# Down projection of a decoder step: a unit's lo weights in one GpSimd operation instead of four

### Which function is being tuned?

```python
D_MODEL = 1024
D_FF = 4 * D_MODEL
def sq_relu_mlp(h, w_up, w_down):
    return jnp.square(jax.nn.relu(h @ w_up)) @ w_down
...
        x = x + g2[:, None, :] * sq_relu_mlp(h, w_up[i], w_down[i])   # twice, i = 0 and 1
```

### What does the change do?

The lo part of a unit's weights was written in four operations, one for each 128 output columns (`mp`), each over 4 x 128 columns and each adding 1 to `d_wlo`. Now one operation writes all 4 x 512 columns and adds 4 (`KH`) at its end. The waits on `d_wlo` are unchanged.

```diff
                         pool.wait_ge(*past(d_whi, v + 1))
-                        for mp in range(KH):
-                            c = slice(mp * P, (mp + 1) * P)
-                            pool.tensor_tensor(dlo[v % 3][:, :, c], src[:, :, c], dhi[v % 3][:, :, c],
-                                               ALU.subtract).then_inc(d_wlo, 1)
+                        pool.tensor_tensor(dlo[v % 3][:], src[:], dhi[v % 3][:], ALU.subtract).then_inc(d_wlo, KH)
```

### What did one profiled run look like?

The page is one execution under the profiler, slowest core; times in us unless marked ns, Lnnn a source line. Parts: engine busy times, 40 slices in busy tenths (PEclk is TensorE's granted clock), DMA queues, the critical chain, the costliest instruction groups (busy, mean ns, idle before and its releaser), DMA issues. The chain is left out here.

```text
span 2285.8 us, 38835 instructions
## 1 busy us (share of the span) xinstructions
PE 2093.7 (92%) x15370; PEld 1919.2 (84%) x15370; DVE 1370.8 (60%) x2155; ACT 1049.6 (46%) x1577; POOL 1046.3 (46%) x693
## 2 busy tenths in 40 slices
PE   5998999779989599999999999685999999999987
PEld 4886489445569599999999999685999999999986
DVE  1524789877541765555565558648655555655596
ACT  4313667746542555455533332265555455333324
POOL 4110011337746254455475557322554455655563
PEclk8998999879999799999999999797999999999997
DMA  8454474500032344444544343203434446443332
GB/s 297 160 159 128 128 229 159 185 20 1 1 113 84 122 146 141 151 156 143 207 169 151 130 153 114 85 4 118 166 134 139 151 151 217 154 157 141 133 138 91
DMA packets 236081, 309.98 MB, mean 136 GB/s; under 512 B 19789, under 2 KB 174653, under 8 KB 228213
## 3 DMA queue, kind: packets, MB, share of 16 engines
q1 hardware_dynamic: 229245, 293.07, 37.8%
q10 hardware_dynamic: 4160, 8.65, 1.0%
q0 software_dynamic: 2496, 5.77, 0.9%
HBM read 225.06 MB, written 80.84 MB: 134 GB/s over the span
## 5 line engine op out<-in xcount | busy, mean ns | idle before, releaser
L2394 PE MATMUL pair<-ohi,rhi 128*128 128x264 f32 x1792 | 516.1, 288 | 41.2 <-DVE olo L2511 40.0
L2394 PE MATMUL pair<-ohi,dhi 128*128 128x264 f32 x1792 | 513.4, 286 | 25.6 <-issue 23.4
L2394 PE MATMUL pair<-ohi,rlo 128*128 128x264 f32 x1792 | 514.2, 287 | 0.0
L2394 PE MATMUL pair<-olo,rhi 128*128 128x264 f32 x1792 | 513.5, 287 | 0.0
L2394 PE MATMUL pair<-ohi,dlo 128*128 128x264 f32 x1792 | 511.6, 286 | 0.0
L2394 PE MATMUL pair<-olo,dhi 128*128 128x264 f32 x1792 | 510.9, 285 | 0.0
L2368 POOL TENSOR_TENSOR rlo<-r,rhi 128x512 fp32r<-128x512 f32 x224 | 337.5, 1540 | 357.0 <-DVE r L2480 342.1
L2394 PEld LDWEIGHTS pair<-ohi,rhi 128*128 128x128 f32 x1792 | 342.1, 191 | 42.7 <-issue 42.6
L2394 PEld LDWEIGHTS pair<-ohi,dhi 128*128 128x128 f32 x1792 | 339.5, 189 | 27.7 <-issue 27.7
L2376 POOL TENSOR_TENSOR dlo<-raw_a,dhi 128x512 fp32r<-128x512 f32 x160 | 283.5, 1803 | 157.5 <-ACT dhi L2289 157.2
L2394 PEld LDWEIGHTS pair<-ohi,rlo 128*128 128x128 f32 x1792 | 342.6, 191 | 0.0
(11 more groups left out here) (342 smaller groups left out, 3629.8 us busy)
## 6 DMA issues: line engine op xcount, KB each, us to landing
hid_spill<-sp SPq DMA_DIRECT2D x224, 264.0 KB, 2.3
o<-hid_spill SPq DMA_DIRECT2D x56, 1056.0 KB, 5.0
r<-in_w_up_dram SPq DMA_DIRECT2D x128, 256.0 KB, 3.3
raw_a<-in_w_down_dram SPq DMA_DIRECT2D x32, 1024.0 KB, 5.3
mraw_i<-in_w_mod_dram SPq DMA_DIRECT2D x20, 1024.0 KB, 5.7
mraw_q<-in_w_mod_dram SPq DMA_DIRECT2D x12, 1024.0 KB, 5.0
x_spill<-x SPq DMA_DIRECT2D x16, 528.0 KB, 6.4
x<-x_spill SPq DMA_DIRECT2D x4, 2112.0 KB, 7.5
```

Of the source, the lines that this page charges most:

```text
L2394: last = pe.matmul(out[:, q, 0:HQ], w[:, k, c], b[:, k, q * HQ:(q + 1) * HQ], start=(fresh and k == 0 and w is w_hi and b is b_hi), stop=( ...
```

### How fast was the old version?

| what | value |
|---|---|
| median of 3 runs | 2287.04 us (2286.95 to 2293.18) |
| the profiled execution: time, span | 2287.49 us, 2285.8 us |
| TensorE matmul, VectorE, GpSimd busy | 92%, 60%, 46% of the span |
| `dlo` operations (128 x 512), fastest and median | 1272 ns, 1292 ns; up to 3459 ns |
| down projection of layer 0, matmuls | from 1119.2 us on |
| TensorE busy from 1160 to 1400 us | 240.00 us |
| TensorE, VectorE busy from 1400 to 1437 us | 25.41 us, 36.76 us |

### What was expected?

TensorE was taken as gapless from the down projection's second unit until the last units, where VectorE bounds. Losses of 2 us (start) and 5 us (end) per layer made 14, taken as 12: 2299 us, 8 in 10 between 2286 and 2307.

### Faster or slower?

The edit cost 0.58% of the run time.

| | before | after |
|---|---|---|
| median time, 6 runs each | 2287.38 us (2286.83 to 2293.18) | 2302.49 us (2297.18 to 2305.79) |
| ratio, 95% interval | | 1.0058 [1.0045, 1.0072], about 13 us slower |
| profiled execution: time, span | 2287.49 us, 2285.8 us | 2298.3 us, 2296.6 us |
| GpSimd busy | 1046.3 us | 951.3 us |
| VectorE busy | 1370.8 us | 1419.5 us |

GpSimd is busy for 95 us less. Only a part of that is work saved: at the fastest lengths, 1.27 us for 512 columns and 4.60 us for 2048, the 56 units need 56 x (4 x 1.27 - 4.60) = 27 us less, and the rest is time that its operations had spent waiting. VectorE is busy for 49 us more, although its work is the same, and the kernel is slower. The mean granted clock of TensorE is 0.950 in both profiled executions, so the clock doesn't make the difference.

What follows compares the result with a forecast made beforehand.

Steps and rivals of the forecast that it cites:

- The step on the mutual wait: Down projection: VectorE and GpSimd wait for each other's operations; VectorE's wait grows from about 1.3 to up to 4.5 us.
- Its rival: Long GpSimd operation lets VectorE in between its parts, saving 0.7 us per unit at the end: about 2283 us; no separate chance.
- 2.5 and 4.5: Last units of each layer: VectorE's waits per unit in us, with four GpSimd operations and with one.
- The term for the end: Last three or four units of each layer, VectorE the bound: longer waits cost 5 us per layer.
- The term for the start: Third unit: olo ends near 1144.6 instead of 1142.5 us, when TensorE wants it; about 2 us lost per layer.
- The sum: Start and end together: 7 us per layer, 14 in both, taken as 12 since the engines' meeting order may shift.
- In the middle, nothing: Second unit until the last units: TensorE has no gap, weights ready ahead, so the lo part's duration costs nothing.

### Why was the prediction right?

**The main cause.** GpSimd's lo operation and a VectorE operation whose inputs all lie in SBUF do not run side by side: one waits until the other is over. One GpSimd operation of 2048 columns lasts 4.61 us where one of 512 lasts 1.29 us. In the last four units of each layer VectorE is the bound, and waits longer for the long ones: its waits there rose from 10.4 to 15.5 us in layer 0. The stretch of these units, measured from one lo part of the hidden operand (`olo`, made by VectorE) to a later one, grew from 52.80 to 57.86 us there and from 52.76 to 57.84 us in layer 1. With the long operation in those four units alone, and four short ones everywhere else, the kernel was 1.0056 [1.0038, 1.0074] times as long as before, as with the whole change (1.0058 [1.0045, 1.0072]). With it in the other 24 units alone the ratio was 1.0008 [0.9995, 1.0022].

**The step on the mutual wait held.** The prediction read it from VectorE operations that were stretched by about one short GpSimd operation, and said that VectorE would wait up to 4.5 us at a stroke. Measured: additions of 6.76 us against 2.35 us alone, a wait of 4.41 us. Its rival, that VectorE gets in between the parts of a long operation and the kernel takes about 2283 us, falls by the same rows: GpSimd's operation ran on to its end (1403.69 us in the trace) and the addition ended 2.2 us later. The Trainium skill says this on the page "SBUF — State Buffer", section "SBUF: two separate sides": the port pair that the two engines share is an exclusive lock, and a GpSimd operation, or a VectorE operation with two SBUF inputs where the GpSimd operation reads SBUF, holds it for the whole instruction. This trace agrees, with the 6.76 us of an addition of two SBUF operands.

**Why fewer operations cost more, though GpSimd works less.** GpSimd's total for a unit fell from 4 x 1.29 = 5.2 to 4.61 us. But between two short operations VectorE gets a turn, and while the next one runs, VectorE drains PSUM for 0.70 us, which goes on undisturbed. Of most short operations after the first only some 0.37 us was then left as a wait. One long operation had at most one such drain over it. In the unit from 1396 us on, in which each GpSimd operation held VectorE up, the waits rose from 2.22 to 4.41 us, where the prediction had 2.5 and 4.5. Cut into two operations of 1024 columns, the waits of the last units came to 12.7 us and the kernel to a ratio of 1.0021 [1.0007, 1.0034], between the two.

**The term for the end held.** The prediction put 5 us per layer; the last units grew by 5.1 us in each of the two layers.

**The term for the start was too large.** It was put at 2 us per layer: the `olo` of the third unit would have to wait for the long operation, and end near 1144.6 us. It ended at 1144.99, and TensorE waited 1.66 us for it in place of 0.22 us. But the prediction held that TensorE has no gap between the second unit and the last ones, and overlooked 0.76 us of waiting at the fourth unit, which is gone after the change. All of TensorE's waits at the start rose by 0.9 us in layer 0 and by 1.8 us in layer 1, 2.7 us in place of 4. The run with long operations in the first 24 units alone shows 2.6 us of these waits in its trace, and its measured loss of some 2 us fits them.

**The sum.** The terms as measured make 5.1 + 5.1 + 0.9 + 1.8 = 12.9 us; the ratio gives some 13 us, with an interval from 10 to 16. The prediction added up 14 us and took 12, because the order in which the two engines meet might shift. That this deduction about makes up for the start term is luck.

**In the middle, nothing, as forecast.** VectorE's `olo` rose from 2760 to 3643 ns on average between 1160 and 1375 us, and TensorE stayed busy for 215.00 of 215.00 us. VectorE is busy for only 141 of these 215 us, so it has slack. That three weight buffers and four PSUM pairs are what keeps its delays from TensorE is argued; no run changed them.

**The handover is not it.** One operation also hands the first quarter of the weights over later. With four short operations and TensorE made to wait for all four, the ratio was 1.0009 [0.9997, 1.0021], at most some 5 us. A share of this in the small loss at the start isn't excluded.

### What carries over to other kernels?

Before merging operations on GpSimd to save their fixed cost, look at what VectorE does meanwhile: where VectorE is the bound and its operations stretch when GpSimd runs, the length of one GpSimd operation is about the length of one wait. Here short operations, with VectorE work on PSUM between its SBUF operations, left 2.22 us of waits for 5.2 us of GpSimd work in a unit. Where TensorE is the bound and never waits, the same waits cost nothing, so ask the question stage by stage. And since operations that wait count as busy, a fall in GpSimd's busy time is not all work saved: of the 95 us here, some 27 were.

### What did the runs show of the hardware?

GpSimd's subtraction of two fp32 operands took 1.27 us for 512 columns, 2.38 us for 1024 and 4.60 us for 2048 at its fastest: about 2.17 ns per column and 0.16 us fixed. So merging four into one can save GpSimd only 3 x 0.16 = 0.5 us, less than a single long wait that it brings (3.07 to 4.41 us).

A VectorE drain with one operand in PSUM and one in SBUF kept its 0.70 us while GpSimd was in its 2048 columns; only operations with all inputs in SBUF were stretched in these rows.
